# Expert weights of a hybrid decoder block: 48 matrices cast in DRAM by quarters, the others loaded as fp32 and cast on the core

## The diff under test

48 matrices (gate and up of experts 0 to 23) are cast in DRAM, each as four DMAs of 2048 columns, placed between the other work of GpSimd, and none at the end of the token, past and heads stages. In the expert stage GpSimd's queue keeps the gathers, the scatters and the overflow matrices. The other 48 main matrices are loaded by SP as fp32 quarters into four staging tiles and cast into their bf16 home, two quarters by VectorE and two by ScalarE. Gate and up have three homes each, down has two; the gather buffers go from 3 to 2, the result buffers from 4 to 3. In the token stage the first group's V products are ordered by weight half, and the transposes of the second group follow later; in the past stage the next group's loads are issued earlier, with four rotation tiles in place of three, and the last states are stored by halves.

```diff
-NPRE = 56
+NPRE = 48
     def precast(pool, n):
-        for i in range(n_pre[0], min(n_pre[0] + n, NPRE)):
-            e_, m = PRE[i]
-            pool.dma_start(out=wp_scr[i], in_=MATS[m][128 * e_:128 * e_ + 128, :]).then_inc(pre_done, 16)
+        for i in range(n_pre[0], min(n_pre[0] + n, 4 * NPRE)):
+            (e_, m), cs = PRE[i // 4], slice(2048 * (i % 4), 2048 * (i % 4) + 2048)
+            pool.dma_start(out=wp_scr[i // 4][:, cs], in_=MATS[m][128 * e_:128 * e_ + 128, cs]).then_inc(pre_done, 16)
 # tokens
+        def value_at(g, i):
+            return divmod(i - 8, 2) if g > 0 else ((i - 8) % 4, (i - 8) // 4)
+        def turned_at(g, i):
+            if g + 1 == NG or (i < 12 if g == 0 else i % 4 != 3):
+                return []
+            return [4 * (g + 1) + (i - 12 if g == 0 else i // 4)]
...
-            sp.wait_ge(wk_load[1], 16)
+            sp.wait_ge(wk_load[2], 16)
...
-            pool.wait_ge(hb_done, 7)
             for n in range(2):
+                if n == 1:
+                    pool.wait_ge(x_load[2], 16)
                 pool.dma_start(out=WV[:, n, :, :].rearrange("p c n -> p (c n)"), in_=wv[n]).then_inc(wv_load[n], 16)
...
                 for tl in range(4):
                     for n in range(2):
                         taken_by(pool, ("V", g, tl, n))
+                    if 2 <= g < NG - 1:
+                        precast(pool, 2)
                 pool.dma_start(out=v_scr[...], in_=Vs[g % 2][...]).then_inc(v_store[g % 2], 16)
-                if g >= 3:
-                    precast(pool, 2)
 # past
+            for t in range(4):
+                load_rot(t)
             for g in range(NPG):
+                if g + 1 < NPG:
+                    load_group(g + 1)
                 if g >= 2:
                     full(sp, ("UF", g - 2, NH - 1, 3))
                 sp.dma_start(out=hg[g % 2][:, :, :], ...).then_inc(hg_load[g % 2], 16)
+                if g + 1 < NPG:
+                    for tl in range(4):
+                        load_rot(4 * (g + 1) + tl)
...
-                if tl % 2 == 1:
-                    precast(pool, 1)
+                if g < NPG - 1:
+                    precast(pool, 2)
 # heads
                     pool.tensor_tensor(out=SGo[:, t, :], ...).then_inc(sgo_done, 1)
+                    if t % 2 == 0:
+                        precast(pool, 1)
...
                 if h + 1 < NH:
                     pool.dma_start(out=WR[:, 0:14336], in_=wown[h + 1]).then_inc(wo_load, 16)
-                precast(pool, 3)
+                    for P in range(2):
+                        for n in (0, 12, 24):
+                            full(pool, ("S", h, P, n))
+                            precast(pool, 1)
 # merge
-                if fc in (2, 3, 4, 5, 7, 9, 10, 11, 12, 13):
-                    precast(pool, 1)
+                if 1 <= fc < 14:
+                    precast(pool, 3)
 # experts
     def slot_of(si, m):
-        return (3 * si + m) % NWS
+        return 2 * (si % 3) + m if m < 2 else 6 + si % 2
+    direct = []
+    for si in range(NS + 1):
+        direct += [(si, m) for m in range(2) if si < NS and not is_over(si) and not is_pre(si, m)]
+        if si > 0 and not is_over(si - 1):
+            direct.append((si - 1, 2))
+    NSTG = 4
+    def free_home(e, si, m):
+        if m < 2 and si >= 3:
+            full(e, ("EG" if m == 0 else "EU", si - 3))
+        if m == 2 and si >= 2:
+            full(e, ("EY", si - 2, 3))
...
+        def cast_quarter(e, i, q4):
+            si, m = direct[i]
+            e.wait_ge(stg_load[q4], 16 * (i + 1))
+            free_home(e, si, m)
+            return WS[slot_of(si, m)][:, 2048 * q4:2048 * q4 + 2048], stg[q4][:, :]
+        def used_next(si):
+            return [i for i, (sj, m) in enumerate(direct) if (sj, m) in ((si + 1, 0), (si + 1, 1), (si, 2))]
 # act_experts, at the end of step si (VectorE the same for quarters 0 and 2)
+            def casts(si):
+                for i in used_next(si):
+                    for q4 in (1, 3):
+                        dst, src = cast_quarter(act, i, q4)
+                        act.copy(out=dst, in_=src).then_inc(cast_a, 1)
 # sp_experts
+            def load_direct(si, m):
+                if (si, m) not in direct:
+                    return
+                i = direct.index((si, m))
+                for q4 in range(4):
+                    if i > 0:
+                        sp.wait_ge(cast_d if q4 % 2 == 0 else cast_a, 2 * (i - 1) + q4 // 2 + 1)
+                    sp.dma_start(out=stg[q4][:, :], in_=MATS[m][..., 2048 * q4:2048 * q4 + 2048]).then_inc(stg_load[q4], 16)
+            for si in range(1, NS + 1):
+                for m in range(2):
+                    if 3 <= si < NS and is_pre(si, m):
+                        free_home(sp, si, m)
+                        load_pre(sp, si, m)
+                    load_direct(si, m)
+                load_direct(si - 1, 2)
```

More of the change, by code:

```diff
@@ L266, in pe_tokens @@
                     mm.then_inc(filled[b], 1)
-                    if i % 4 == 3 and g + 1 < NG:
-                        turn(4 * (g + 1) + i // 4)
+                    for t in turned_at(g, i):
+                        turn(t)
         def free_group(e, g):
@@ L316, in act_tokens @@
                         act.copy(out=Vs[g % 2][:, 0:4, tl, 0:128], in_=pb[b][:, :].rearrange("p (h d) -> p h d", d=128)).then_inc(taken[b], 1)
-                    if i % 4 == 3 and g + 1 < NG:
-                        turned(4 * (g + 1) + i // 4)
+                    for t in turned_at(g, i):
+                        turned(t)
                         if g + 2 < NG:
-                            square(4 * (g + 2) + i // 4)
+                            square(t + 4)
             for s in range(2):
@@ L362, in dve_tokens @@
                         dve.tensor_copy(out=Vs[g % 2][:, 4:8, tl, 0:128], in_=pb[b][:, :].rearrange("p (h d) -> p h d", d=128)).then_inc(taken[b], 1)
-                    if i % 4 == 3 and g + 1 < NG:
-                        turned(4 * (g + 1) + i // 4)
+                    for t in turned_at(g, i):
+                        turned(t)
                         if g + 2 < NG:
-                            scale(4 * (g + 2) + i // 4)
+                            scale(t + 4)
         def pool_tokens(pool):
@@ L412, in build @@
         KRb = [tmp(f"KRb{i}", [128, 4, 1024], BF16) for i in range(2)]
-        rotp = [tmp(f"rotp{i}", [128, 2, NH, 64]) for i in range(3)]
+        rotp = [tmp(f"rotp{i}", [128, 2, NH, 64]) for i in range(4)]
         t1 = [tmp(f"t1_{i}", [128, 512]) for i in range(2)]
         t2 = [tmp(f"t2_{i}", [128, 512]) for i in range(2)]
-        Ub = [tmp(f"Ub{i}", [128, D], BF16) for i in range(2)]
+        Ub = [tmp(f"Ub{i}", [128, 1024], BF16) for i in range(2)]
         gam = tmp("gam", [128, 4, NH])
@@ L425, in sp_past, with load_group, load_rot @@
             sp.dma_start(out=gam[:, :, :], in_=cols_d[:, :, :]).then_inc(gam_load, 16)
-            for g in range(NPG):
[L427 to L435, removed]
+            def load_group(g):
+                if g >= 2:
+                    full(sp, ("KB", g - 2, 3, 1))
+                sp.dma_start(out=hTg[g % 2][:, :, :].rearrange("p c s -> p (c s)"), in_=hT_scr[g]).then_inc(hT_load[g % 2], 16)
+            def load_rot(t):
+                if t >= 4:
+                    taken_by(sp, ("KB", (t - 4) // 4, (t - 4) % 4, 1))
+                sp.dma_start(out=rotp[t % 4][:, :, :, :].rearrange("p a h j -> p (a h j)"), in_=rotp_d[t]).then_inc(rotp_load[t % 4], 16)
+            for t in range(4):
+                load_rot(t)
+            for g in range(NPG):
+                if g + 1 < NPG:
+                    load_group(g + 1)
                 if g >= 2:
@@ L479, in rotate @@
                 if n == 0:
-                    dve.wait_ge(rotp_load[t % 3], 16 * (t // 3 + 1))
+                    dve.wait_ge(rotp_load[t % 4], 16 * (t // 4 + 1))
                 if i >= 2:
                     dve.wait_ge(kr_added, i - 1)
-                cos = rotp[t % 3][:, 0, 4 * n:4 * n + 4, :]
-                sin = rotp[t % 3][:, 1, 4 * n:4 * n + 4, :]
+                cos = rotp[t % 4][:, 0, 4 * n:4 * n + 4, :]
+                sin = rotp[t % 4][:, 1, 4 * n:4 * n + 4, :]
                 pv = pb[b][:, :].rearrange("p (h a j) -> p h a j", a=2, j=64)
@@ L505, in dve_past @@
                             taken_by(dve, ("UF", g - 2, j, q))
[L506 to L508 removed]
+                            half = q // 2
+                            if g == NPG and j >= 1 and q % 2 == 0:
+                                dve.wait_ge(u_store[half], 16 * j)
+                            dst = Ub[half][:, q % 2 * 512:q % 2 * 512 + 512] if g == NPG else us
                             dve.scalar_tensor_tensor(out=dst, in0=us, scalar=gam[:, 3, j:j + 1], in1=pb[b][:, :],
@@ L513, in act_past @@
             for j in range(NH):
-                for q in range(4):
-                    taken_by(act, ("UF", NPG - 1, j, q))
```

(80 more changed lines are left out.)

63 lines of the change are left out of this document (32 added, 31 removed).

## What the kernel has to compute

```python
def reference(x, ...):
    h = rmsnorm(x, norm_mix_w[l])
    mq, mk, mv, rq, rk, rv, rg, ga, gr = jnp.split(h @ w_in[l], split_points, axis=-1)
    o_a = moba_attention(mq, mk, mv)                  # 8 heads of 128, top 3 past blocks of 256
    y_r = jax.nn.silu(rg) * head_group_norm(retention(rotary(rq), rotary(rk), rv)) * ret_gn_w[l]
    x = x + (sigmoid(ga) * (o_a @ w_branch_moba) + sigmoid(gr) * (y_r @ w_branch_ret)) @ w_out
    h = rmsnorm(x, norm_ffn_w[l])
    y = 0
    for e in range(32):                               # comb is zero but for two experts of a token
        act = jax.nn.silu(h @ w_gate[e]) * (h @ w_up[e])      # 2048 -> 512
        y = y + comb[:, e:e + 1] * (act @ w_down[e])          # 512 -> 2048
    return rmsnorm(x + y, norm_final_w)
```

## Where the time went without the edit

| | before |
|---|---|
| median of 3 runs | 3575.32 us |
| the profiled execution's own time | 3596.49 us |
| its span, slowest core | 3594.9 us |
| PE busy | 2743.1 us (76%) |
| DVE busy | 1082.6 us (30%) |
| ACT busy | 832.6 us (23%) |
| POOL busy | 521.9 us (15%) |
| casting queue q0 | 331.49 MB, 60.1% of 16 engines |
| plain queue q1 | 320.84 MB, 27.5% of 16 engines |
| HBM read, written | 1065.57 MB, 244.65 MB |

### Its profile

The page is one execution under the profiler, slowest core; times in us unless marked ns, Lnnn a source line. Parts: engine busy times, 40 slices in busy tenths (PEclk is TensorE's granted clock), DMA queues, the critical chain, the costliest instruction groups (busy, mean ns, idle before and its releaser), DMA issues.

```text
span 3594.9 us, 43662 instructions; the slowest of 8 cores (3534.8 to 3594.9 us)
## 1 busy us (share of the span) xinstructions
PE 2743.1 (76%) x14918; PEld 1337.8 (37%) x14918; DVE 1082.6 (30%) x2173; ACT 832.6 (23%) x1467; POOL 521.9 (15%) x565
## 2 busy tenths in 40 slices
PE   3999994799868898988885999887367675676530
PEld 1444442344424444444442434334133333333210
DVE  2323220255525444445540100015511111111113
ACT  3223220000005544545550100003011111121111
POOL 1000000111101122211111111100112121112103
PEclk9889997899979999999987999998688887888775
DMA  9877999899969999999997899966599999999967
GB/s 242 225 183 155 183 178 136 192 164 186 178 172 138 171 168 165 159 154 151 169 161 160 119 140 144 132 184 199 187 271 242 256 251 248 271 234 223 180 200 266
DMA packets 98259, 677.14 MB, mean 188 GB/s; under 512 B 24192, under 2 KB 33024, under 8 KB 59008
## 3 DMA queue, kind: packets, MB, share of 16 engines
q0 software_dynamic: 41584, 331.49, 60.1%
q1 hardware_dynamic: 45568, 320.84, 27.5%
q10 hardware_dynamic: 10896, 22.02, 1.6%
HBM read 1065.57 MB, written 244.65 MB: 364 GB/s over the span
## 4 chain that ended last, share of the span: by engine, by line
PE 55%; DMA 25%; another core or an unknown queue 5%; DVE 5%; issue 4%; ACT 2%; POOLq 2%; SPq 1%; POOL 1%; DVEq 0%; ACTq 0%
DMA e_Xg<-h_scr,s_gidx 8%; PE pb L257 7%; PE pb L264 6%; PE pb L780 6%; PE pb L1664 5%; PE pb L687 5%; PE pb L1069 4%; PE pb L1652 3%; PE pb L740 3%; DMA h_hTg<-hT_scr 3%; PE pb L730 3%; DMA w_WR<-wgab 2%; PE pb L457 2%; PE pb L1085 2%
## 5 line engine op out<-in xcount | busy, mean ns | idle before, releaser
L841 ACT ACTIVATE h_PT<-pb 128x512 bf16<-128x512 f32 (+2 forms) x544 | 247.9, 530 | 37.0 <-PE pb L730 31.7
L1639 PE MATMUL pb<-s_ident,e_Xg 128*128 128x128 bf16 x752 | 66.6, 259 | 246.5 <-DMA e_Xg<-h_scr,s_gidx 246.5
L257 PE MATMUL pb<-h_hTg,a_WK 128*128 128x512 bf16 x1024 | 239.7, 398 | 17.6 <-DVE h_hTg L341 17.6
L264 PE MATMUL pb<-a_WV,h_hTg 128*128 128x512 bf16 x1024 | 235.8, 394 | 0.0
L457 PE MATMUL pb<-w_WR,h_hTg 128*128 128x512 bf16 x768 | 177.0, 386 | 67.9 <-POOLq L147 49.1
L780 PE MATMUL pb<-w_WR,h_hTg 128*128 128x512 bf16 x1024 | 228.8, 379 | 0.0
L730 PE MATMUL pb<-h_QT,h_KT 128*128 128x512 bf16 (+2 forms) x544 | 209.1, 399 | 22.0 <-ACT h_PT L841 14.9
L929 DVE TENSOR_TENSOR h_PT<-h_PT,h_M 128x512 bf16<-128x512 bf16 (+1 forms) x480 | 189.9, 398 | 113.9 <-ACT h_PT L841 84.3
L740 PE MATMUL pb<-h_V,h_PT 128*128 128x129 bf16 x1824 | 204.1, 234 | 15.0 <-DVE h_PT L929 10.4
L469 PE MATMUL pb<-b_hg,b_KRb 128*128 128x512 bf16 x768 | 180.6, 391 | 44.9 <-DVE b_Ub L509 35.7
L1069 PE MATMUL pb<-h_hTg,w_WR 128*128 128x512 bf16 x704 | 160.3, 390 | 45.7 <-POOLq L147 27.1
(11 more groups left out here) (264 smaller groups left out, 3697.9 us busy)
## 6 DMA issues: line engine op xcount, KB each, us to landing
wp_scr<-weg POOLq DMA_DIRECT2D x28, 2048.0 KB, 43.9
wp_scr<-weu POOLq DMA_DIRECT2D x28, 2048.0 KB, 48.9
s_Wo<-wp_scr SPq DMA_DIRECT2D x28, 2048.0 KB, 27.1
s_WS<-wp_scr SPq DMA_DIRECT2D x26, 2048.0 KB, 24.6
h_hTg<-wed POOLq DMA_DIRECT2D x16, 2048.0 KB, 44.2
s_WS<-wed POOLq DMA_DIRECT2D x15, 2048.0 KB, 39.2
a_xst<-xs SPq DMA_DIRECT2D x28, 1024.0 KB, 16.6
w_WR<-wown POOLq DMA_DIRECT2D x8, 3584.0 KB, 32.6
```

What stands on the lines that cost most here:

```text
L257: mm = pe.matmul(pb[b][:, :], lhsT=WK[:, i, c, :], rhs=hTg[g % 2][:, c, :], start=(c == 0), stop=(c == 15))
L264: mm = pe.matmul(pb[b][:, :], lhsT=hTg[g % 2][:, c, tl * 128:(tl + 1) * 128], rhs=WV[:, n, c, :], start=(c == 0), stop=(c == 15))
L841: act.activation(out=PT[n % 4][:, 0:w], in_=pb[b][:, 0:w], func=AF.Exp, scale=SCALE).then_inc(taken[b], 1)
```

## A guess before measuring

The expert stage was taken as bound by its DMA engines, busy for 0.96 of 897 us and given more to do. The terms -30 -40 -45 +60 gave -55 us, from 3575 to 3520 us, range 3430 to 3610.

## Timing with the edit

The kernel now needs 0.99% more time.

The changed kernel takes 3614.89 us (median of 11 runs, 3595.6 to 3897.98) against 3583.07 us for the kernel before in the same comparison: 1.0099 times the time before, 95% interval 1.0063 to 1.0136. It is a little slower, by about 35 us. (Both kernels have runs near 3800 us and above, in which the cores of one die ran at a lower clock; the ratio leaves them out.)

The account below looks back on a forecast made before the run.

Parts of the forecast that it names:

- What the change removes ahead of the experts: Stages before the experts: fewer DRAM casts, no end-of-stage precast, reordered loads; -30, -40 and -45 us.
- the drain: End of the token stage: the precast issued by GpSimd goes, and with it most of a 33 us drain; -30 us.
- heads, merge and start: The heads' end, the merge's weight waits and the start, put together at -45 us.
- The eight matrices that lose their copy in DRAM: Expert stage: eight matrices go from 6.2 us as bf16 to 12.3 us as fp32, +49 us.
- The price of a matrix: Expert stage: about forty matrices go from 10.9 us on the casting queue to 12.3 us as fp32, +56 us.
- Two more matrices loaded ahead: Expert stage: two more matrices are loaded ahead, -12 us.
- perhaps 33 us of imperfect overlap come back: Expert stage: 33 us lost to imperfect overlap are won back, leaving the stage at +60 us.
- the case for a slower end: Expert stage: four staging quarters and two in-order casting engines idle the DMA engines; stage 1,080, whole 3655 us; over 2% slower 0.14.

Follow-up runs that it names:

- both edits: The changed kernel with the overflow step's down matrix issued behind the next gather and the four staging tiles used as eight halves: 1.0067 times before, 3597.87 us.
- the gathers first: The changed kernel with GpSimd issuing the down matrix of an overflow step one step later, behind the next gather: 1.0013 times before, 3581.02 us.

## Afterwards

### Why the prediction was wrong

**In short.** The kernel was forecast 1.5% faster (3520 us, range 3430 to 3610) and is 1.0% slower, 3615 us.

**Main cause.** The expert stage became 113 us longer (901 to 1014) where 60 were forecast, more than the stages ahead of it gained. About 55 of the 113 are the eight matrices that lost their copy in DRAM, which the forecast had; the other 58 are the path on which the weights come. The weights' new path into the experts is slower than the casting DMA that it replaced. With the old expert stage behind the changed front, so with the same 48 matrices left to convert, the kernel took 0.9924 of the time before, and with the new one 1.0099: about 62 us (60 in the stage by the median of the eight cores). With 56 matrices in DRAM under both, the old stage took 901 us and the new one 942. The new stage also has two gather buffers in place of three and three result buffers in place of four, which were not tried apart. It is not that its transfers cost more work: the DMA engines were busy for 908 us in the old stage on this front and for 902 in the new one. They stood idle for 112 us in place of 48. Two waits were changed one at a time. GpSimd's in-order queue holds the gather that stands behind the down matrix of an overflow step; with that matrix issued one step later the kernel was at 1.0013, 31 us back. The staging tiles hold one matrix and make a load follow the casts of the one before it; with the tiles used by halves it was at 1.0033, 24 us back (12 in the stage by the median of the cores).

**What the change removes ahead of the experts: right in the sum.** Forecast was 115 us (70 for the drain and the past stage, 45 in heads, merge and start). The expert stage began 103 us earlier: past with the drain 459 to 403, heads 882 to 834, from there to the experts 9 less, start and tokens 10 more. So past gave 56 of its 70, and the start did not gain. The core read in the trace before was behind the others; by the median of the eight cores the experts began 86 us earlier, so 103 is the upper end.

**The eight matrices that lose their copy in DRAM: right, but told by half.** The forecast was +49 us in the expert stage; with the old path there it was 901 to 956 us, +55 (+49 by the median of the cores). What I had not said is that this trades one stage for another. With the copies put back, the expert stage fell from 1014 to 942 us and the heads stage grew from 834 to 910: moving them is worth nothing either way. The experts then began 74 us later, so most of the 103 us that the front gained (77 of 86 by the medians of the cores) are these bytes, which come back later.

**The price of a matrix, 10.9 us cast by the DMA and 12.3 us as fp32, +56 us for forty: wrong.** The 10.9 us came from a queue in which the gathers and scatters were mixed in, 25 MB in 75 us, 3.0 us for each MB against 5.9 for a casting load. Between the old stage with 38 and with 46 casting loads the queue's time grew by 12.3 us a matrix, the price of the fp32 load, and so the engines' busy time was the same for both paths, 908 and 902 us.

**Two more matrices loaded ahead, -12 us: wrong.** Two more bf16 loads were ahead, but two casting loads that the old stage had ahead of its start were not; nearly every fp32 quarter was loaded within the stage. On the same front the new stage moved 4 MB more, not less (315 against 311 MB).

**The failed step: "perhaps 33 us of imperfect overlap come back".** The old stage had 36 us of DMA idle, and I took it that freeing the gathers would win them. In place of that the idle grew by 76 us, to 112. The gathers were freed of the casting loads and landed 16.2 us after their issue in place of 39.7, but TensorE waited for them 246.5 us before and 253.0 us after, as they were issued late. I read the gather wait as an effect of the casting loads in GpSimd's queue and did not look for the other thing that stands in it: the down matrix of an overflow step waits there for its buffer, 8 us before and 17 us or more after, ahead of a gather that TensorE needs soon. The four staging tiles I had named only in the case for a slower end, at 1,080 us for the stage. The stage came to 1014, between that and the 957 of my sum. (That case was also added up wrongly: 183 us more in the stage and 115 less ahead of it give 3643, not 3655.) By chance the errors went opposite ways: I had 93 us more DMA work in the stage where 37 came, and 33 us less idle time where 76 more came. The first error hid half of the second.

**Why repair of the waits gives little.** With both edits the kernel is at 1.0067 (1.0039 to 1.0096), no better than with one. The idle time did fall further, to 60 us, but the same 315 MB kept the DMA engines busy for 937 us in place of 902. Counting what is read and written, with each casting load at 4.2 MB read for 2.1 MB moved, the stage moved 294 MB in 901 us before (214.5 MB moved and 38 x 2.1), 311 MB in 956 us with the old path on the changed front (214.4 and 46 x 2.1), 326 and 325 GB/s, and 315 MB in 1014, 990 and 997 us with the new path, as it stood, with the gathers first, and with both edits: 311, 318 and 316 GB/s. At 326 GB/s the 315 MB would take 967 us. So, as an estimate by the old path's rate, of the 113 us about 66 are bytes that were put into this stage, and about 47 are the rate at which they come. That 326 GB/s is what the DRAM gives is not shown: outside the expert stage the kernel before moved 377 GB/s (1310 less 294 MB in 2694 us). The Trainium skill gives in "DMA: Bandwidth & Descriptors", section "Specifications", about 358 GB/s of DRAM bandwidth as the limit for each core, half of what a stack gives its two. The span averages lie near it, 364 GB/s before, 360 with the old stage on the changed front and 355 after, but the 377 outside the expert stage are above it and the expert stage's 311 to 326 below, so by these traces it is the bound of neither.

**Not settled.** Why the new path does not reach the old one's 326 GB/s even with both edits and the DMA engines busy for 0.94 is not shown, nor why the same bytes then keep them busy for longer. With both edits TensorE still waited 64 us for gathers and 244 us for casts, so the waits were eased and not ended. Smaller packets, a third staging or gather buffer and the order of plain and fp32 loads on SP were not tried apart. Spreading the fp32 matrices over the stage did not help (stage 1028 us), so their crowding at the end is not it. The comparison of the two-edit kernel with the single edits is across chips, with intervals that nearly touch.

### What to carry to other kernels

When the DMA engines are busy for most of every stage, count what each stage moves: matrices taken out of one stage and loaded in another gave 76 us and cost 72 here. A DMA that converts on the way needs no staging and no engine. With staging tiles that hold one matrix, loads and casts followed each other; finer tiles in the same memory gave back 24 us, and more tiles were not tried. The check is the DMA engines' busy share, not the casting engines' spare time. A price per matrix read from a queue's share must be taken without the other traffic of that queue. When a queue is cleared of its largest entries, read what is left in it for waits, since one entry waiting for a buffer holds all that stand behind it.

### What the runs showed of the hardware

The casting DMA and the plain fp32 load of the same matrices took the same share of the DMA engines, 908 and 902 us for the whole stage on the same front, although the first writes half the bytes into the core's memory. Eight more casting loads took 98 us more of the engines, 12.3 us each. What the two share is the 4.2 MB read from DRAM.

VectorE turned a quarter of 128x2048 fp32 into bf16 in 1.22 us, ScalarE in 1.90 us. The casts that TensorE waited for, 139 us in the kernel after, are ScalarE's; it has the slower cast and also the last quarter of each matrix, and which of the two counts was not tried. The Trainium skill describes in "VectorE: DVE Perf Modes", section "Mode 2×_2P — use both read ports for one tensor", a mode in which a copy within SBUF gives two results per cycle even for fp32. VectorE's 1.22 us, 1.7 elements per ns in each partition, agrees: at the 0.96 GHz that the Trainium skill gives in "VectorE: DVE Perf Modes", section "Specifications", it is, as an estimate, 1.7 results per cycle.

The mask loads of the heads stage, 1.7 to 1.9 MB each, landed in 17.1 us (median) and nobody waited with the DMA engines' share at 0.77; with 32 more casts of 0.5 MB in the same stage and a share of 0.95 they took 24.3 us and VectorE waited 64.3 us for them. The share alone does not decide it: in the kernel before, with whole matrices cast and a share of 0.94, they landed in 12.3 us (median) and VectorE waited 7.5 us.
